# Hybrid decoder step on Trainium2: small loads on another queue, modulation in pairs on four column groups, h behind each pair

## The chip, the cores and the metric

The kernel runs on one core of a Trainium2 chip. The metric is the device time of one execution in microseconds (us), as the median of several runs. Times inside the kernel are given in us from the start of the profiled span. The engines are named as in the profile: PE is TensorE (matmuls and transposes), PEld its weight loads, DVE VectorE, ACT ScalarE, POOL GpSimd, SP SyncE, which issues nearly all DMAs.

## What is computed

One layer of a hybrid decoder for a prompt (1024 tokens of 1024 channels) and eight single-token samples. The change touches only the head of it:

```python
shift, scale, gate = jnp.split(c @ ada_w + ada_b, 3, axis=-1)
h = x * (1.0 + scale[:, None]) + shift[:, None]
...
aq, af, ai, az, bx, bz, cq, ckv, cg, cz, mg = jnp.split(h @ w_in, splits, axis=-1)
```

c has 9 rows (8 samples, 1 prompt). ada_w is 1024 x 3072 in float32, so shift and scale together read 8 MB of weights for very little arithmetic. h is then the input of every projection of the layer; the first of them is the attention query (cq, 512 columns). Everything after that (three mixers, their gates, the output projection, a LayerNorm) is left as it is.

## The kernel before

Each engine has its own instruction stream; they meet at semaphores. Work is written out by hand in each stream in the order in which it runs, so an instruction that waits holds up everything behind it on its engine.

*Loads (SP, from L624).* SP issues the rows of c, the constants const_g, then twelve small tensors (seven into `prmr`, two into `cstr`, two into `posr`, one into `xs`), then eight blocks of ada_w (`adw`, 1 MB each, 256 columns, four buffers: block i of 4 to 7 waits until block i-4 has been used), with the first four token tiles of x (`xin`, 512 KB each) between blocks 0 to 3 and three halves of the query weights (`w_raw`, 512 KB each) behind blocks 4, 5 and 6. Then come the other four token tiles, the constants const_c (after all eight blocks are used) and the fourth half of the query weights. Blocks 0 to 3 are the shift, 4 to 7 the scale.

*Conditioning (PE L1045 to L1065, DVE L2134 to L2149).* PE waits until all small loads are in (one semaphore), turns them, and DVE copies the columns out (`ct` is c turned). Then for each block PE multiplies the 9 columns of `ct` with 256 columns of the block over eight steps of k, each product in one column group (partitions 0 to 8) of a PSUM bank; DVE copies the 9 x 256 result to `mod_rows`; PE turns it to columns one block later. When all eight blocks are turned, DVE adds the bias and 1 for the scale, in two instructions over all sixteen 128-channel groups.

*h (PE L1084, ACT L1729, DVE L2159 and L2160).* For each half hf of the prompt (4 tiles, 512 tokens) and each of the eight channel groups d, PE turns four 128 x 128 tiles of x into a PSUM bank (`x_columns`), ACT multiplies and adds (`hraw`), DVE writes the rounded high part (cast) and the rest (tensor_tensor) of h. Four PSUM banks and four hraw buffers are passed round. ACT starts only when the modulation of all channels is there. PE issues the eight x_columns of the first half and four of the second, then waits for the first half of h (`h_ready` 1).

*Query weights (POOL L910, L911).* For each half of a weight unit POOL writes the high part (cast) and the rest; `half_split` counts the halves. Units 0 and 1, two halves each, are the query weights.

*First projection (PE L1030, L1019, L1084, L1102, L1107).* PE waits for all four split halves, then goes over t = 0 to 8: t = 0 are the samples (`project_samples`: four column groups side by side), t = 1 to 8 the token tiles, each with two units of 24 matmuls (8 steps of k by three products of high and low parts). The other four x_columns of the second half of the prompt stand in pairs behind t = 0 and t = 1. From t = 2 on the rotated query of tile t-1 is turned (`transpose_q`), which needs ACT's copy and DVE's rotation of it; ACT's copy of tile 1 waits for the second half of h (`h_ready` 2). The loads and splits of all later weights wait on counts that PE, POOL and the later stages give, not on the clock.

Of the kernel before, what the change touches and what calls it, by code (L numbers as in the profile page):

```python
# [27 lines left out]
P = 128  # L28
# [244 lines left out]
def layer_program(nc, ctx, a, o):  # L273
# [80 lines left out]
    MODR = sb("mod_rows", O_F + 16384, [2 * D], parts=9)  # L354
# [255 lines left out]

    block = ctx.enter_context(nc.Block())
# [3 lines left out]
    def _(sp):  # L615
# [10 lines left out]
        r = 0  # L626
        for n in ("ada_b", "a_norm_g", "b_conv_w", "b_conv_b", "b_gate_a_b", "b_gate_x_b", "b_lambda"):
            src = a[n]
            src = (src[0] if len(src.shape) == 2 else src[0].rearrange("w c -> (w c)")).rearrange("(j p) -> j p", p=P)
            sp.dma_start(PRMR[r:r + src.shape[0], :], src).then_inc(ld["g"], 16)  # L630
            r += src.shape[0]
        sp.dma_start(CSTR[0:24, :], a["state_conv"][0].rearrange("b w c -> (b w) c")).then_inc(ld["g"], 16)
        sp.dma_start(CSTR[24:32, :], a["state_rglru"][0]).then_inc(ld["g"], 16)
        for h in range(2):
            sp.dma_start(POSR[:, h, :], a["c_cmp_pos"][0].rearrange("c j d -> (c j) d")).then_inc(ld["g"], 16)
        sp.dma_start(XS, a["x_sample"].rearrange("b t d -> (b t) d")).then_inc(ld["x"], 16)
# [25 lines left out]
        for i in range(8):  # L662
            if i >= 4:
                sp.wait_ge(e("ada_used"), i - 3)
            sp.dma_start(ADW[:, i % 4], adv[:, :, 256 * i:256 * i + 256]).then_inc(adw_in[i % 4], 16)
            if i < 4:
                sp.dma_start(XIN[:, i], xv[:, i]).then_inc(ld["x"], 16)
            elif i < 7:
                load_half((i - 4) // 2, (i - 4) % 2)
# [4 lines left out]
        load_half(1, 1)  # L674
# [333 lines left out]
    def _(pe):  # L1008
# [45 lines left out]
        def modulation(i):  # L1054
            pe.wait_ge(adw_in[i % 4], 16 * (i // 4 + 1))
            if i >= 2:
                pe.wait_ge(e("mod_row"), i - 1)
            for k in range(8):
                last = mm(ps[0:9, 4 + i % 2, 0:256], lhsT=CT[:, k, :], rhs=ADW[:, i % 4, k, :], start=(k == 0), stop=(k == 7))
            last.then_inc(e("ada_used"), 1)  # L1060

        def modulation_columns(i):
# [5 lines left out]
        for i in range(8):  # L1068
            modulation(i)
            if i:  # L1070
                modulation_columns(i - 1)
# [1675 lines left out]
```

## Time and profile before

| what | value |
| --- | --- |
| time before, median of 3 runs (lowest to highest) | 1681.45 us (1680.3 to 1682.37) |
| the profiled execution's own time | 1684.96 us |
| its span in the trace | 1683.2 us |
| mean granted TensorE clock | 0.976 |
| PE busy | 1548.0 us (92%) |
| PEld busy | 1371.5 us (81%) |
| DVE busy | 871.7 us (52%) |
| ACT busy | 563.8 us (33%) |
| POOL busy | 472.4 us (28%) |
| DMA queue q1 (SP's) | 127.19 MB |

Busy times are totals over the span; they overlap. The first of the page's 40 slices (42 us each) has a PE busy share of six tenths and 297 GB/s of DMA traffic, the highest of all slices; the second has seven tenths. From the third on PE is at nine tenths or so in most of the slices. A clock of 1.00 in a view is TensorE's full clock (2.4 GHz), 0.50 the lower level (1.2 GHz).

### The profile page before, as it was taken

The numbers are of one execution on the slowest core, as the hardware profiler recorded it, in microseconds if no ns is written. First come the engines' busy times: TensorE is split into PE (matmuls) and PEld (weight loads), VectorE is DVE, ScalarE is ACT, GpSimd is POOL, SyncE is SP. The second block draws the span as 40 slices with busy tenths as digits, with TensorE's granted clock in tenths as the row PEclk, the third lists the DMA queues.
The fourth block names the chain that finished last, engine by engine and source line by source line (L and its number), as shares of the span: only waits on it lengthen the run. The fifth ranks groups of instructions, "written<-read, shape, count | busy, mean of one in ns | idle before, by whom it ended". The sixth has DMA issues, their size and how long they took to land.

```text
span 1683.2 us, 34452 instructions
## 1 busy us (share of the span) xinstructions
PE 1548.0 (92%) x14100; PEld 1371.5 (81%) x14100; DVE 871.7 (52%) x1525; ACT 563.8 (33%) x1128; POOL 472.4 (28%) x461
## 2 busy tenths in 40 slices
PE   6799989989998999999989998999899998999997
PEld 2699976666666888888869998889798887999997
DVE  1652357666652333332333257667763475457578
ACT  0312235545451332323212234646342665001100
POOL 1103101000003112111131257677672141234500
PEclk9999989999999999999989999999999998999999
DMA  9422120000006344343234311212032020644422
GB/s 297 141 71 64 28 89 1 1 1 2 1 12 165 102 116 128 114 118 114 68 99 128 107 44 41 65 40 79 26 121 63 27 67 15 213 163 153 150 88 78
DMA packets 136847, 143.14 MB, mean 85 GB/s; under 512 B 17110, under 2 KB 126706, under 8 KB 135922
## 3 DMA queue, kind: packets, MB, share of 16 engines
q1 hardware_dynamic: 127698, 127.19, 24.7%
q10 hardware_dynamic: 8992, 13.74, 2.3%
q8 instruction: 112, 1.84, 0.4%
q14 instruction: 45, 0.37, 0.1%
HBM read 115.62 MB, written 29.40 MB: 86 GB/s over the span
## 4 chain that ended last, share of the span: by engine, by line
PE 51%; DVE 7%; ACT 6%; issue 2%; POOL 1%; DMA 1%; SPq 0%; POOLq 0%; ACTq 0%; DVEq 0%
PE ps L1019 41%; PE ps L1338 2%; DVE xq L2501 1%; ACT xq L1995 1%; PE ps L1351 1%; PE ps L1030 1%; PE ps L1538 1%; ACT srw L1912 1%; PE ps L1634 1%; ACT L1892 1%; DVE sel L2385 0%; PE ps L1545 0%; DMA w_raw<-in_w_out 0%; DVE att L2518 0%; PE ps L1552 0%
## 5 line engine op out<-in xcount | busy, mean ns | idle before, releaser
L1019 PE MATMUL ps<-w_hi,h_hi 128*128 128x256 f32 x704 | 203.4, 289 | 4.5 <-DVE csr L2412 1.6
L1019 PE MATMUL ps<-h_hi,w_hi 128*128 128x344 f32 x600 | 201.3, 335 | 6.0 <-POOL w_lo L911 2.9
L1019 PE MATMUL ps<-w_lo,h_hi 128*128 128x256 f32 x704 | 199.1, 283 | 1.2 <-issue 1.2
L1019 PE MATMUL ps<-w_hi,h_lo 128*128 128x256 f32 x704 | 198.7, 282 | 0.0
L1019 PE MATMUL ps<-h_lo,w_hi 128*128 128x344 f32 x600 | 195.2, 325 | 0.0
L1019 PE MATMUL ps<-h_hi,w_lo 128*128 128x344 f32 x600 | 194.6, 324 | 0.0
L1019 PE MATMUL ps<-h_hi,wg_hi 128*128 128x344 f32 x432 | 145.4, 337 | 16.9 <-ACT gate_stage L1866 15.5
L910 POOL CAST w_hi<-w_raw 128x1024 fp32r<-128x1024 f32 (+1 forms) x48 | 54.5, 1136 | 329.2 <-DMA w_raw<-in_w_in 140.4
L1019 PEld LDWEIGHTS ps<-w_hi,h_hi 128*128 128x128 f32 x704 | 133.9, 190 | 6.9 <-DVE csr L2412 1.9
L1019 PE MATMUL ps<-h_lo,wg_hi 128*128 128x344 f32 x432 | 139.4, 323 | 0.0
L1019 PE MATMUL ps<-h_hi,wg_lo 128*128 128x344 f32 x432 | 139.1, 322 | 0.0
L1019 PEld LDWEIGHTS ps<-w_lo,h_hi 128*128 128x128 f32 x704 | 133.9, 190 | 1.7 <-issue 1.7
L1019 PEld LDWEIGHTS ps<-w_hi,h_lo 128*128 128x128 f32 x704 | 133.9, 190 | 0.0
L1019 PEld LDWEIGHTS ps<-h_hi,w_hi 128*128 128x128 f32 x600 | 116.7, 194 | 9.1 <-POOL w_lo L911 3.6
L911 POOL TENSOR_TENSOR w_lo<-w_raw,w_hi 128x1024 fp32r<-128x1024 f32 (+1 forms) x48 | 116.4, 2426 | 3.8
L1019 PEld LDWEIGHTS ps<-h_lo,w_hi 128*128 128x128 f32 x600 | 116.0, 193 | 0.7 <-issue 0.2
L1019 PEld LDWEIGHTS ps<-h_hi,w_lo 128*128 128x128 f32 x600 | 115.9, 193 | 0.0
L921 POOL TENSOR_TENSOR qt<-qt,to 128x512 f32<-128x512 f32 x16 | 20.3, 1267 | 317.0 <-DVE to L2314 317.0
L1019 PEld LDWEIGHTS ps<-h_hi,wg_hi 128*128 128x128 f32 x432 | 82.4, 191 | 31.1 <-ACT gate_stage L1866 18.0
L1815 ACT ACTIVATE pr<-ps,nm 128x640 f32<-128x640 f32 (+7 forms) x128 | 88.4, 697 | 38.2 <-DVE nm L2274 32.0
L2501 DVE TENSOR_TENSOR xq<-xq,aq 128x128 f32<-128x128 f32 x112 | 81.5, 728 | 19.5 <-ACT xq L1995 14.9
L1866 ACT ACTIVATE gate_stage<-ps 128x344 f32<-128x344 f32 x54 | 24.7, 457 | 199.3 <-PE ps L1019 196.9
(463 smaller groups left out, 3569.2 us busy)
## 6 DMA issues: line engine op xcount, KB each, us to landing
w_raw<-in_w_in SPq DMA_DIRECT2D x46, 512.0 KB, 4.8
sgm<-gate_spill SPq DMA_DIRECT2D x22, 516.0 KB, 5.9
gate_spill<-gate_stage ACTq DMA_DIRECT2D x54, 172.0 KB, 2.0
w_raw<-in_w_in SPq DMA_DIRECT2D x34, 256.0 KB, 4.3
adw<-in_ada_w SPq DMA_DIRECT2D x8, 1024.0 KB, 11.5
pgc<-in_cache_nsa_kv SPq DMA_DIRECT2D x64, 128.0 KB, 2.8
pg<-in_cache_nsa_kv SPq DMA_DIRECT2D x64, 128.0 KB
w_raw<-in_w_branch SPq DMA_DIRECT2D x12, 512.0 KB, 5.5
```

What stands on the lines that cost most here:

```text
L910: st(nc.gpsimd.tensor_copy(hi[:, k, 0:width], raw))
L911: st.fire(nc.gpsimd.tensor_tensor(lo[:, k, 0:width], raw, hi[:, k, 0:width].bitcast(F32), SUB), half_split)
L921: st(nc.gpsimd.tensor_tensor(d3, d3, TO[:, i % 2, :].rearrange("p (a c) -> p a c", a=4), ADD), e("to_added"))
L1019: last = mm(out, lhsT=l, rhs=r, start=(first and i == 0 and j == 0), stop=(final and i == n - 1 and j == 2), skip_group_check=joint)
L1030: last = mm(ps[32 * g:32 * g + 8, b, 0:cols], lhsT=HS[:, k, :], rhs=wslot(units[c // 256])[x].bitcast(F32)[:, k, c % 256:c % 256 + cols], ...
L1338: last = mm(ps[half, bank + q, P * j:P * j + P], lhsT=buf[:, s, j, 256 * par + c:256 * par + c + 64], rhs=ID, start=True, stop=True)
L1351: last = mm(ps[:, 3, P * c:P * c + P], lhsT=W1S[:, c, j].rearrange("p x o -> p (x o)"), rhs=CMT[:, c, :, j, :], start=(j == 0), stop=(j == 7))
L1538: mm(ps[s0:s0 + m, 5, s0 + m:s0 + 2 * m], lhsT=XQ[:, q % 2, i, c0:c0 + m], rhs=XQ[:, q % 2, i, c0 + m:c0 + 2 * m], start=True, stop=True)
L1634: last = mm(ps[:, 3 + b, 0:CH], lhsT=GWB[:, (j - 1) % 2, x, :], rhs=BU[:, (j - 1) % 2, CH * c:CH * c + CH], start=True, stop=True)
L1815: st.fire(A(PR[:, u % 2, P * n * g:P * n * g + P * n], src, ACT.Exp, bias=NM[:, 4 * (u % 2) + g:4 * (u % 2) + g + 1], scale=-1.0, accum_ou ...
L1866: st(A(GST[:, s], ps[:, 1, 0:CH], ACT.Tanh, scale=0.5), gate_free)
L2501: st(tt(xv, xv, qv, MUL))
```

## The change

The eight blocks are taken in the order MODS = (0, 4, 1, 5, 2, 6, 3, 7), so that two successive blocks give shift and scale of the same two channel groups. Each block's product is spread over four column groups of 64 columns. `modulation_columns` writes pair p to PSUM bank 6 or 7 by turns, and DVE completes each pair on its own (`mod_columns`). ACT's h rows wait for their pair only; x_columns of the first half are placed between the modulation blocks 4 to 7 on PE, and DVE's h rows likewise. The twelve small loads are issued by ACT. The third query half is loaded after block 7 instead of behind block 6, and the fourth right behind it, before tiles 4 to 7 of x. PE begins the projection with unit 0 of tiles 1 to 3, for which the first two split halves are enough, with all eight x_columns of the second half in pairs between the products and behind the samples; the samples follow, then unit 1 of tiles 1 to 3. `mod_rows` lies elsewhere in SBUF.

```diff
--- before.py
+++ after.py
...
-    MODR = sb("mod_rows", O_F + 16384, [2 * D], parts=9)
+    MODR = sb("mod_rows", O_CS, [2 * D], parts=9)
...
+    MODS = (0, 4, 1, 5, 2, 6, 3, 7)
+
...
@@ -623,17 +625,6 @@
         for k, src in ((0, a["c_sample"]), (8, a["c_prompt"])):
             sp.dma_start(C9[k:k + src.shape[0], :], src).then_inc(ld["g"], 16)
         sp.dma_start(G, const_g).then_inc(ld["g"], 16)
-        r = 0
-        for n in ("ada_b", "a_norm_g", "b_conv_w", "b_conv_b", "b_gate_a_b", "b_gate_x_b", "b_lambda"):
...
-        sp.dma_start(XS, a["x_sample"].rearrange("b t d -> (b t) d")).then_inc(ld["x"], 16)
         adv = a["ada_w"][0].rearrange("(k p) n -> p k n", p=P)
         xv = a["x_prompt"][0].rearrange("(t p) d -> p t d", p=P)
         half = [0]
@@ -659,19 +650,19 @@
             for hf in range(UNITS[u][2]):
                 load_half(u, hf)
 
-        for i in range(8):
-            if i >= 4:
-                sp.wait_ge(e("ada_used"), i - 3)
-            sp.dma_start(ADW[:, i % 4], adv[:, :, 256 * i:256 * i + 256]).then_inc(adw_in[i % 4], 16)
-            if i < 4:
-                sp.dma_start(XIN[:, i], xv[:, i]).then_inc(ld["x"], 16)
-            elif i < 7:
-                load_half((i - 4) // 2, (i - 4) % 2)
+        for n, i in enumerate(MODS):
+            if n >= 4:
+                sp.wait_ge(e("ada_used"), n - 3)
+            sp.dma_start(ADW[:, n % 4], adv[:, :, 256 * i:256 * i + 256]).then_inc(adw_in[n % 4], 16)
+            if n < 4:
+                sp.dma_start(XIN[:, n], xv[:, n]).then_inc(ld["x"], 16)
+            elif n < 6:
+                load_half(0, n - 4)
+        load_unit(1)
         for i in range(4, 8):
             sp.dma_start(XIN[:, i], xv[:, i]).then_inc(ld["x2"], 16)
         sp.wait_ge(e("ada_used"), 8)
         sp.dma_start(CC, const_c).then_inc(ld["cc"], 16)
-        load_half(1, 1)
         sp.wait_ge(act3.full, 16)
         for i in range(4):
             sp.dma_start(ADG[:, i], adv[:, :, 2 * D + 256 * i:2 * D + 256 * i + 256]).then_inc(adw_in[i], 16)
@@ -1051,31 +1042,23 @@
         last.then_inc(e("cols_psum"), 1)
         pe.wait_ge(e("ct_ready"), 1)
 
-        def modulation(i):
-            pe.wait_ge(adw_in[i % 4], 16 * (i // 4 + 1))
-            if i >= 2:
-                pe.wait_ge(e("mod_row"), i - 1)
+        def modulation(n):
+            pe.wait_ge(adw_in[n % 4], 16 * (n // 4 + 1))
+            if n >= 2:
+                pe.wait_ge(e("mod_row"), n - 1)
             for k in range(8):
-                last = mm(ps[0:9, 4 + i % 2, 0:256], lhsT=CT[:, k, :], rhs=ADW[:, i % 4, k, :], start=(k == 0), stop=(k == 7))
+                for g in range(4):
+                    last = mm(ps[32 * g:32 * g + 9, 4 + n % 2, 0:64], lhsT=CT[:, k, :], rhs=ADW[:, n % 4, k, 64 * g:64 * g + 64],
+                              start=(k == 0), stop=(k == 7))
             last.then_inc(e("ada_used"), 1)
 
-        def modulation_columns(i):
-            pe.wait_ge(e("mod_row"), i + 1)
-            for j in (2 * i, 2 * i + 1):
-                last = nc.tensor.transpose(ps[:, 6, 9 * j:9 * j + 9], MODR[:, P * j:P * j + P], ID[0:9, 0:9])
+        def modulation_columns(n):
+            pe.wait_ge(e("mod_row"), n + 1)
+            if n >= 4:
+                pe.wait_ge(e("mod_ready"), n // 2 - 1)
+            for j in (2 * MODS[n], 2 * MODS[n] + 1):
+                last = nc.tensor.transpose(ps[:, 6 + n // 2 % 2, 9 * j:9 * j + 9], MODR[:, P * j:P * j + P], ID[0:9, 0:9])
             last.then_inc(e("cols_psum"), 1)
-
-        for i in range(8):
-            modulation(i)
-            if i:
-                modulation_columns(i - 1)
-        modulation_columns(7)
-
-        pe.wait_ge(ld["x"], 5 * 16)
-        for d in range(8):
-            dc = slice(P * d, P * d + P)
-            last = nc.tensor.transpose(ps[:, 7, 320 + 8 * d:328 + 8 * d], XS[:, dc], ID[0:8, 0:8])
-        last.then_inc(e("cols_psum"), 1)
 
         def x_columns(hf, d):
 
@@ -1084,12 +1067,36 @@
                 last = nc.tensor.transpose(ps[:, b, P * t:P * t + P], XIN[:, 4 * hf + t, P * d:P * d + P], ID)
             last.then_inc(act3.full, 1)
 
+        modulation(0)
+        modulation(1)
+        modulation_columns(0)
+        modulation(2)
+        modulation_columns(1)
+        modulation(3)
+        modulation_columns(2)
+        modulation_columns(3)
+        pe.wait_ge(ld["x"], 5 * 16)
+        pe.wait_ge(e("mod_ready"), 1)
         for d in range(8):
-            x_columns(0, d)
-        pe.wait_ge(ld["x2"], 4 * 16)
-        pe.wait_ge(hraw_ring.free, 1)
-        for d in range(4):
-            x_columns(1, d)
+            dc = slice(P * d, P * d + P)
+            last = nc.tensor.transpose(ps[:, 6, 320 + 8 * d:328 + 8 * d], XS[:, dc], ID[0:8, 0:8])
+        last.then_inc(e("cols_psum"), 1)
+        x_columns(0, 0)
+        x_columns(0, 1)
+        modulation(4)
+        x_columns(0, 2)
+        modulation(5)
+        modulation_columns(4)
+        x_columns(0, 3)
+        modulation_columns(5)
+        modulation(6)
+        x_columns(0, 4)
+        x_columns(0, 5)
+        modulation(7)
+        modulation_columns(6)
+        modulation_columns(7)
+        x_columns(0, 6)
+        x_columns(0, 7)
         pe.wait_ge(e("h_ready"), 1)
 
         def tok_cols(t):
@@ -1107,23 +1114,37 @@
                 last = nc.tensor.transpose(ps[:, 6 + b, P * i:P * i + P], QRTOK[:, P * i:P * i + P], ID)
             last.then_inc(tr.full, 1)
 
+        def query(b, t, half):
+
+            return split_product(ps[:, b, 256 * half:256 * half + 256], wslot(half), H, range(8), slice(0, 256), tok_cols(t), False)
+
+        weights(0)
+        first = [p1.acquire(pe) for t in range(4)]
+        for t in range(1, 4):
+            query(first[t], t, 0)
+            if t == 1:
+                pe.wait_ge(ld["x2"], 4 * 16)
+                pe.wait_ge(e("mod_ready"), 5)
+            x_columns(1, 2 * t - 2)
+            x_columns(1, 2 * t - 1)
         weights(1)
         for t in range(9):
             if t == 2:
                 drain(act3)
             if t == 5:
                 pe.wait_ge(e("h_ready"), 2)
-            b = p1.acquire(pe)
             if t == 0:
-                last = project_samples(b, 0, 1)
+                last = project_samples(first[0], 0, 1)
+            elif t < 4:
+                last = query(first[t], t, 1)
             else:
+                b = p1.acquire(pe)
                 for half in range(2):
-                    last = split_product(ps[:, b, 256 * half:256 * half + 256], wslot(half), H, range(8),
-                                         slice(0, 256), tok_cols(t), False)
+                    last = query(b, t, half)
             last.then_inc(p1.full, 1)
-            if t < 2:
-                x_columns(1, 4 + 2 * t)
-                x_columns(1, 5 + 2 * t)
+            if t == 0:
+                x_columns(1, 6)
+                x_columns(1, 7)
             if t >= 2:
                 transpose_q(t - 1)
         pe.wait_ge(p1.full, 9)
@@ -1716,14 +1737,27 @@
             for g in range(4):
                 st(A(dst[:, cols * g:cols * g + cols], ps[32 * g:32 * g + 8, b, 0:cols], CP), sem_ if g == 3 else None)
 
+        r = 0
+        for n in ("ada_b", "a_norm_g", "b_conv_w", "b_conv_b", "b_gate_a_b", "b_gate_x_b", "b_lambda"):
+            src = a[n]
+            src = (src[0] if len(src.shape) == 2 else src[0].rearrange("w c -> (w c)")).rearrange("(j p) -> j p", p=P)
+            act.dma_start(PRMR[r:r + src.shape[0], :], src).then_inc(ld["g"], 16)
+            r += src.shape[0]
+        act.dma_start(CSTR[0:24, :], a["state_conv"][0].rearrange("b w c -> (b w) c")).then_inc(ld["g"], 16)
+        act.dma_start(CSTR[24:32, :], a["state_rglru"][0]).then_inc(ld["g"], 16)
+        for h in range(2):
+            act.dma_start(POSR[:, h, :], a["c_cmp_pos"][0].rearrange("c j d -> (c j) d")).then_inc(ld["g"], 16)
+        act.dma_start(XS, a["x_sample"].rearrange("b t d -> (b t) d")).then_inc(ld["x"], 16)
+
         act.wait_ge(e("ct_ready"), 1)
         st(A(LN[:, 16:20], PRM[:, 56:60], ACT.Abs))
         st(A(LN[:, 16:20], LN[:, 16:20], ACT.Exp, scale=-1.0))
         st(A(LN[:, 16:20], LN[:, 16:20], ACT.Ln, bias=1.0), e("lam_ln"))
 
-        act.wait_ge(e("mod_ready"), 1)
         def h_rows(hf, d):
 
+            if hf == 0 and d % 2 == 0:
+                act.wait_ge(e("mod_ready"), d // 2 + 1)
             s = hraw_ring.acquire(act)
             b = act3.take(act) + 4 * hf
             st(A(HRAW[:, s], ps[:, b, :], ACT.Identity, bias=MOD[:, d, 8:9], scale=MOD[:, 8 + d, 8:9]), act3.free)
@@ -2141,24 +2175,53 @@
         st(V.tensor_scalar_mul(C8[:, 0:4], LN[:, 20:24], -LRU_C))
         st(V.tensor_scalar_mul(C8[:, 4:8], LN[:, 20:24], LRU_C), e("prm8_ready"))
         st(V.tensor_scalar_mul(PRM[:, 24:28], PRM[:, 24:28], 0.25))
-        for i in range(8):
-            v.wait_ge(e("ada_used"), i + 1)
-            st(cp(MODR[:, 256 * i:256 * i + 256], ps[0:9, 4 + i % 2, 0:256]), e("mod_row"))
-        v.wait_ge(e("cols_psum"), 9)
-        st(tt(MOD[:, 0:16, :], ps[:, 6, 0:144].rearrange("p (j c) -> p j c", c=9), bc(PRM[:, 0:16].unsqueeze(2), [P, 16, 9]), ADD))
-        st(V.tensor_scalar_add(MOD[:, 8:16, :], MOD[:, 8:16, :], 1.0), e("mod_ready"))
-        v.wait_ge(e("cols_psum"), 10)
-        st(tt(HS, ps[:, 7, 320:384].rearrange("p (d b) -> p d b", d=8), MOD[:, 8:16, 0:8], MUL))
+        def mod_row(n):
+            v.wait_ge(e("ada_used"), n + 1)
+            for g in range(4):
+                c = 256 * MODS[n] + 64 * g
+                st(cp(MODR[:, c:c + 64], ps[32 * g:32 * g + 9, 4 + n % 2, 0:64]), e("mod_row") if g == 3 else None)
+
+        def mod_columns(p):
+            v.wait_ge(e("cols_psum"), (3, 5, 8, 10)[p])
+            d2 = slice(2 * p, 2 * p + 2)
+            st(tt(MOD.rearrange("p (x d) c -> p x d c", x=2)[:, :, d2], ps[:, 6 + p % 2, 0:144].rearrange("p (x d c) -> p x d c", x=2, c=9)[:, :, d2],
+                  bc(PRM[:, 0:16].rearrange("p (x d) -> p x d", x=2)[:, :, d2].unsqueeze(3), [P, 2, 2, 9]), ADD))
+            st(V.tensor_scalar_add(MOD[:, 8 + 2 * p:10 + 2 * p, :], MOD[:, 8 + 2 * p:10 + 2 * p, :], 1.0), e("mod_ready"))
+
+        def h_rows(hf, d):
+            hc = slice(NS + 512 * hf, NS + 512 * hf + 512)
+            s = hraw_ring.take(v)
+            st(cp(H[0][:, d, hc], HRAW[:, s]))
+            st(tt(H[1][:, d, hc], HRAW[:, s], Hf[0][:, d, hc], SUB), hraw_ring.free)
+
+        mod_row(0)
+        mod_row(1)
+        mod_row(2)
+        mod_columns(0)
+        mod_row(3)
+        mod_columns(1)
+        h_rows(0, 0)
+        h_rows(0, 1)
+        mod_row(4)
+        h_rows(0, 2)
+        mod_row(5)
+        h_rows(0, 3)
+        mod_columns(2)
+        h_rows(0, 4)
+        mod_row(6)
+        h_rows(0, 5)
+        mod_row(7)
+        mod_columns(3)
+        h_rows(0, 6)
+        h_rows(0, 7)
+        st.mark(e("h_ready"))
+        st(tt(HS, ps[:, 6, 320:384].rearrange("p (d b) -> p d b", d=8), MOD[:, 8:16, 0:8], MUL))
         st(tt(HS, HS, MOD[:, 0:8, 0:8], ADD))
         st(cp(H[0][:, :, 0:8], HS))
-        st(tt(H[1][:, :, 0:8], HS, Hf[0][:, :, 0:8], SUB))
-        for hf in range(2):
-            hc = slice(NS + 512 * hf, NS + 512 * hf + 512)
-            for d in range(8):
-                s = hraw_ring.take(v)
-                st(cp(H[0][:, d, hc], HRAW[:, s]))
-                st(tt(H[1][:, d, hc], HRAW[:, s], Hf[0][:, d, hc], SUB), hraw_ring.free)
-            st.mark(e("h_ready"))
+        st(tt(H[1][:, :, 0:8], HS, Hf[0][:, :, 0:8], SUB), e("mod_ready"))
+        for d in range(8):
+            h_rows(1, d)
+        st.mark(e("h_ready"))
 
 
         def rope(dst, src, tab, n, sem_, parts=P):
```

## Rows read from the trace of the kernel before

**Rows 1.** The page: the chain by engine; ada issues (count, KB each, us to landing)
```profile
PE 51%; DVE 7%; ACT 6%; issue 2%; POOL 1%; DMA 1%; SPq 0%; POOLq 0%; ACTq 0%; DVEq 0%
...
adw<-in_ada_w SPq DMA_DIRECT2D x8, 1024.0 KB, 11.5
```

**Rows 2.** Stretches: busy us (count) of PE, PEld, DVE, ACT, POOL; PEclk; DMA; GB/s
```profile
20.00:30.00 10.00, 9.18 (x45) 3.70 (x43) 1.23 (x3) 0.00 (x0) 0.00 (x0) 1.00 1.07 362
```

**Rows 3.** SP's DMA issues in order of time: start, length, line, tile
```profile
1.89 0.39 SPq L630 DMA_DIRECT2D prmr<-in_ada_b  x1
...
6.82 0.41 SPq L665 DMA_DIRECT2D adw<-in_ada_w  x1
...
18.34 0.43 SPq L665 DMA_DIRECT2D adw<-in_ada_w  x1
```

**Rows 4.** PE in order of time, 0 to 50 us; [idle before <- releaser]
```profile
7.70 0.36 PE L1045 MATMUL ps<-const_g,prmr 60*128 60x60 f32 x1 [7.70 <-DMA posr<-in_c_cmp_pos]
...
12.27 8.43 PE L1059 MATMUL ps<-adw,ct 128*9 128x256 f32 x32 [2.55 <-DMA adw<-in_ada_w]
...
39.81 3.62 PE L1059 MATMUL ps<-adw,ct 128*9 128x256 f32 x16 [2.09 <-DMA adw<-in_ada_w]
...
44.30 3.62 PE L1059 MATMUL ps<-adw,ct 128*9 128x256 f32 x16 [0.65 <-DMA adw<-in_ada_w]
```

**Rows 5.** POOL in order of time: the third half of the query weights
```profile
41.32 1.04 POOL L910 CAST w_hi<-w_raw 128x1024 fp32r<-128x1024 f32 x1 [1.06 <-DMA w_raw<-in_w_in]
42.44 2.34 POOL L911 TENSOR_TENSOR w_lo<-w_raw,w_hi 128x1024 fp32r<-128x1024 f32 x1
```

**Rows 6.** DVE and ACT in order of time: last block to first h
```profile
48.03 0.41 DVE L2146 COPY mod_rows<-ps 9x256 f32<-9x256 f32 x1 [4.08 <-PE ps L1059]
...
49.23 0.20 DVE L2149 TENSOR_SCALAR mod<-mod 128x72 f32<-128x72 f32 x1
...
53.66 0.78 ACT L1729 ACTIVATE hraw<-ps,mod 128x512 f32<-128x512 f32 x1 [0.19 <-ACT hraw L1729]
```

**Rows 7.** DVE and POOL in order of time, fourth weight half beside h
```profile
53.28 0.43 DVE L2159 CAST h_hi<-hraw 128x512 fp32r<-128x512 f32 x1
53.74 0.69 DVE L2160 TENSOR_TENSOR h_lo<-hraw,h_hi 128x512 fp32r<-128x512 f32 x1
...
55.41 2.40 POOL L911 TENSOR_TENSOR w_lo<-w_raw,w_hi 128x1024 fp32r<-128x1024 f32 x1
55.65 2.72 DVE L2160 TENSOR_TENSOR h_lo<-hraw,h_hi 128x512 fp32r<-128x512 f32 x1
```

**Rows 8.** PE, ACT and DVE in order of time, samples to tile 3 of the projection
```profile
63.23 0.61 PE L1030 MATMUL ps<-w_hi,h_samples 128*8 128x128 f32 x8 [3.03 <-DVEq L152]
...
68.30 1.09 PE L1084 MATMUL ps<-const_g,xin 128*128 128x128 f32 x8
69.14 0.36 PE L1019 MATMUL ps<-w_hi,h_hi 128*128 128x256 f32 x1
...
79.06 0.60 ACT L1749 ACTIVATE qtok<-ps 128x512 f32<-128x512 f32 x1 [0.40 <-DVEq L152]
...
82.58 0.29 DVE L2174 TENSOR_TENSOR qrtok<-rta,rtb 128x128 f32<-128x128 f32 x1
...
83.98 0.36 PE L1019 MATMUL ps<-w_hi,h_hi 128*128 128x256 f32 x1
...
89.75 0.60 PE L1102 MATMUL ps<-const_g,qtok 128*128 128x128 f32 x4
```

**Rows 9.** Stretches of 1 us of PE alone: us, busy (count), PEclk, DMA, GB/s
```profile
60.00:61.00 1.00, 0.20 (x1) 0.50 0.06 16
...
66.00:67.00 1.00, 1.00 (x39) 0.87 0.00 0
```

**Rows 10.** PE in order of time: four column groups of 64 columns, first and last
```profile
140.58 0.30 PE L1030 MATMUL ps<-w_hi,h_samples 128*8 128x64 f32 x8
...
142.26 0.29 PE L1030 MATMUL ps<-w_lo,h_samples 128*8 128x64 f32 x8
```

More of the change, by code:

```diff
@@ L625, in _ @@
         sp.dma_start(G, const_g).then_inc(ld["g"], 16)
-        r = 0
-        for n in ("ada_b", "a_norm_g", "b_conv_w", "b_conv_b", "b_gate_a_b", "b_gate_x_b", "b_lambda"):
[L628 to L635, printed above, removed]
-        sp.dma_start(XS, a["x_sample"].rearrange("b t d -> (b t) d")).then_inc(ld["x"], 16)
         adv = a["ada_w"][0].rearrange("(k p) n -> p k n", p=P)
```

## The prediction

> **What bounds the kernel now.** I read the page's chain first: over the whole span PE holds 51% of it and DMA 1% [rows 1]. That is an average of a long PE-bound body, and it says nothing of the head, where the change lies. So I read stretches of 10 us next. From 20 to 30 us the DMA engines are busy all the time (share 1.07) and move 362 GB/s, while PE is busy 9.18 of 10 us [rows 2]: both near their limit, and the chain in order of time must say which of them sets the pace. What the change is worth is how much earlier PE reaches the body; that gain is kept if the later loads and splits wait for counts only, as they do.
>
> Then I followed the head in order of time. SP issues the small loads from 1.89 us and the first ada block at 6.82 [rows 3]. PE starts on the blocks at 12.27 and on the last at 44.30, released by the DMA each time, and the wait is longest for the seventh, 2.09 us at 39.81 [rows 4]. So the loads set the pace, and ending the modulation sooner is a matter of bytes and their start; making its matmuls shorter saves only the last block's. Behind the last block stands a serial tail: 44.30 to 63.23, 18.9 us, in which all sixteen channel groups are modulated at once and eight h rows go through ACT and DVE before the first product of the projection starts [rows 4, 8].
>
> I fix two marks. T0 is the time at which the first half of h is there: 63.2 before (PE's samples start at 63.23) [rows 8]. E is the end of tile 3 with both sets of transposes behind it: its products end at 89.75, and eight transposes take 69.14 - 68.30 = 0.84 us, so E is 90.6 before [rows 8]. Behind E both kernels issue the same work.
>
> **Start of the loads.** With the twelve small loads on ACT's queue, the first block is issued where the first small one stood: 1.89 instead of 6.82, so 4.93 us sooner [rows 3]. The small tensors (some 0.15 MB) now share the stream; at 362 GB/s that is 0.4 us back. The third query half (0.52 MB) no longer stands ahead of the last block. POOL got that half at 41.32, 1.5 us after the seventh block's 39.81 [rows 4, 5], so the last block gains 1.5. It lands at 44.30 - 4.93 + 0.4 - 1.5 = 38.3.
>
> PE must not be late for that. The small loads landed at 7.70, a little over 1 us after the last was issued, and `ct` was ready before 12.27 [rows 3, 4]. Issued by ACT from about 0.8 us on they should be there at 6.5 to 9, and the first block would be multiplied at about 10. SP reaches the fifth block, which waits for that, at 18.34 - 4.93 = 13.4 [rows 3], and a block lands a median 11.5 us behind its issue [rows 1], so the stream runs dry only if `ct` comes after some 20 us.
>
> A rule speaks to this place. In the Trainium skill, DMA: Bandwidth & Descriptors, section Issuing engines are not separate DMA queues, loads issued on several engines run on the same DMA engines and interleave, and only the issue time is saved. By that rule the 4.9 us of issue are all that this edit brings and the small loads have to share with the blocks; no row here shows two busy queues together. If the small ones waited for the whole first 6 MB, it would be the second rival below.
>
> **From the last block to h.** *Modulation.* A block's 8 k steps take 3.62 us now [rows 4]. Sixteen k steps on four column groups of 64 columns went from 140.58 to 142.26, so 0.112 each [rows 10]: 8 of them with their drain are 1.1 us at full clock. But PE will be idle most of the time from 10 to 49 us. Around 60:61 us, after a stretch in which it waited for ACT and DVE, the granted clock was 0.50, the 1.2 GHz level, and came back in the slice 66:67 under dense work [rows 9]. So I take 2.0 us (bounds 1.1 and 2.2): done at 40.3.
> *Rows and columns.* Four copies of 9 x 64 replace one of 0.41 for 9 x 256 [rows 6]; between 0.10 (a quarter) and 0.41 each, I take 0.24, near the 0.20 of a 128 x 72 operation [rows 6]: 1.0 us, 41.3. Turning and the first DVE instruction of the pair: 0.8, 42.1. The seven other sets of copies, and the extra waits on PE and DVE, lie in the loads' time.
> *A lock with POOL.* The change puts both halves of unit 1 behind the last block: landing at 39.8 and 41.3, each is worth 1.04 + 0.08 + 2.34 = 3.46 us of POOL [rows 5]. POOL is then busy from 39.8 to 46.8 without a break, exactly beside the tail. Before, one such half met h: DVE's 0.69 us operation took 2.72 when it was issued 0.24 after POOL's 2.40, and ended 0.56 after it [rows 7]. So DVE gets one instruction with two SBUF operands (or a fast copy) through per POOL instruction. I apply that: the instruction that adds 1 is held to 43.3; ACT's two h rows of 0.78 with 0.19 between [rows 6] end at 44.2 and 45.2; the first cast is caught by POOL's last instruction (44.4 to 46.8) and ends at about 46.9; then 0.69, 0.43, 0.69 [rows 7] with gaps of 0.04: T0 = 48.9.
> Without the lock, from 42.1: 0.25, 1.75 of ACT, 0.13, then 1.2 of DVE behind ACT's second row: T0 = 45.4. With both DVE rows held twice, T0 = 50.5.
>
> **From h to E.** Before, E - T0 = 90.6 - 63.2 = 27.4. After, PE does: unit 0 of tiles 1 to 3; four pairs of x_columns; the samples; unit 1. A unit of 24 matmuls is (89.75 - 83.98)/2 = 2.88 [rows 8]; a pair of x_columns 0.84, with waits 0.9; the samples took 68.30 - 63.23 = 5.07 with 1.5 us lost to the low clock, so 3.5 [rows 8, 9]. The low clock costs the same 1.5 again, now in the first units. So unit 1 of tile 1 ends at T0 + 1.5 + 4 x 2.88 + 4 x 0.9 + 3.5 = T0 + 20.1. ACT's copy starts there and the chain from it to the end of DVE's rotation is 82.87 - 79.06 = 3.8 us [rows 8]. Tile 2's unit ends at T0 + 23.0, so PE stalls about 1 us until T0 + 24.0. Turning 0.8, unit 1 of tile 3 2.88: 27.7; but the next copy and rotation, 24.4 + 3.9, are later at 28.3; turning 0.8: E = T0 + 29.1. The interleaving thus gives back 1.7 us: two pairs of x_columns moved behind T0 (before, four x_columns of the second half ran ahead of it) and short tiles that don't cover the rotation. The second tiles of x land by about 47 (all eight blocks, 8 x tiles and four halves at 362 GB/s from about 4 us), so nothing waits for them.
>
> **Sum.** E moves from 90.6 to 48.9 + 29.1 = 78.0, that is -12.6. The profiled execution spent 1683.2 us in its span and 1.8 around it, and the latter stays: its own time becomes 1684.96 - 12.6 = 1672.4. It is 3.5 above the median of the runs, so against that I forecast 1681.45 - 12.6 = 1668.9, rounded to 1669.
>
> **Rivals.**
> *No lock* (20%). If POOL's splits fall beside DVE's PSUM copies instead, or the halves land a little later, T0 = 45.4 and the gain is 12.6 + 3.5 = 16.1: 1665.4. For it: 0.3 us decides which DVE instruction is caught. Against: POOL has 7 us of work in a tail of 10.
> *Small loads late* (17%). Queued beside 6 MB of blocks and x, `ct` comes at 21 instead of 10. The fifth block is then issued at 22.5 instead of 13.4; it lands at about 22.5 + 2.4 + 2.9 (its 1 MB) = 27.8 against 25.3. This 2.5 us, and about 1 more for catching up, goes to T0: 1669 + 3.5 = 1672.5. For it: 12 loads of small rows on a queue whose engines are saturated from 9 us on. Against: they are issued before most of the blocks.
> *Given back later* (10%). E moves, but something behind it doesn't: half of the gain stays, 1675.2. For it: the chain holds 49% that is not PE [rows 1]. Against: all of it waits on counts given by PE, POOL and the stages, none on time, and the DMA moves its bytes in 1% of the chain [rows 1].
> *Slower* (3%). SP now waits for the first split before it issues x tiles 4 to 7. If that split is late, PE stands in front of the x_columns behind its first unit, at T0 + 4.4 = 53.3, with all else queued behind. From a landing of 53.3 on each us costs one; it is slower than before by over 0.2% from 53.3 + 12.6 + 3.4 = 69.3, say 1686 at 70. They are due at 47, so it needs 22 us of delay; the first query half should land some 1.5 us behind the fourth block, at about 26, and its split of 3.5 us is over at 30.
> My forecast has 50%, between 1666.5 and 1671.5.
>
> **Range and chances.** From the no-lock case with 1.5 us of run to run and clock below it, to the given-back case: 1664 to 1675.5. A difference of 0.2%, 3.4 us, is about what a measurement of this kernel tells from no change. All cases but the slow one are below 1678.1; I leave 4% for within 0.2%, 3% for slower, 93% for faster.
>
> **What would show it.** First ada block issued at 1.9; last one's matmuls at 38 (later: small loads or stream); matmuls of that block 1.1 or 2.0 us (clock); POOL's casts and subtractions of w_hi and w_lo from 40 to 47 with DVE instructions on h of over 1.5 us beside them (none: no lock); first projection product at 49; one gap of 1 us ahead of the first transposes of the query; a granted clock near 0.5 between 15 and 50 us. Wrong altogether if PE's first projection product is later than 57, or if E moves by 12 and the total by less than 8.

## The result, and the profile after

The changed kernel takes 1675.66 us (median of 14 runs, 1671.63 to 1679.69) against 1681.43 us for the kernel before in the same sessions: a ratio of 0.9964, with a 95% interval from 0.9955 to 0.9973. It is 5.8 us faster by the medians (0.36%), where 12.6 were forecast, and at 1675.7 it lies just outside the stated range of 1664 to 1675.5. The profiled execution took 1675.99 us, its span 1674.2.

The loads came as forecast. SP's issues and PE in order of time, of the changed kernel (start, length, engine, line, out<-in; the idle time before and its releaser in brackets); the rows of before are [rows 3] and [rows 4]:

```profile
1.89 0.43 SPq L656 DMA_DIRECT2D adw<-in_ada_w  x1
...
10.76 0.36 PE L1036 MATMUL ps<-const_g,prmr 60*128 60x60 f32 x1 [10.76 <-DMA posr<-in_c_cmp_pos]
...
15.92 0.38 SPq L656 DMA_DIRECT2D adw<-in_ada_w  x1
...
21.99 1.90 PE L1051 MATMUL ps<-adw,ct 128*9 128x64 f32 x64 [1.42 <-DMA adw<-in_ada_w]
...
38.50 0.38 PE L1060 MATMUL ps<-const_g,mod_rows 9*128 9x9 f32 x2 [3.45 <-DVE mod_rows L2182]
38.80 1.90 PE L1051 MATMUL ps<-adw,ct 128*9 128x64 f32 x64
40.63 1.87 PE L1067 MATMUL ps<-const_g,xin 128*128 128x128 f32 x8
42.43 1.08 PE L1051 MATMUL ps<-adw,ct 128*9 128x64 f32 x64
...
50.01 1.97 PE L1067 MATMUL ps<-const_g,xin 128*128 128x128 f32 x8
54.62 0.58 PE L1010 MATMUL ps<-w_hi,h_hi 128*128 128x256 f32 x1 [2.65 <-DVEq L152]
```

The first block is issued at 1.89 instead of 6.82. The fourth is still released by the DMA (21.99). But the seventh, at 38.80, is not: PE had been waiting 3.45 us for DVE's copy of modulation rows, needed by the transposes that stand ahead of it. The eighth is finished at 43.5, and the first product of the projection, T0 in the prediction's sum, comes at 54.62: 8.6 us sooner than before, not 14.3. The end of tile 3, E in the prediction, comes at 84.2 (the first product behind its transposes starts at 84.21): 6.4 us sooner, not 12.6.

DVE and POOL in the same stretch say why (same columns; for before see [rows 5] to [rows 7]):

```profile
28.96 2.42 POOL L902 TENSOR_TENSOR w_lo<-w_raw,w_hi 128x1024 fp32r<-128x1024 f32 x1
29.19 2.73 DVE L2195 TENSOR_TENSOR h_lo<-hraw,h_hi 128x512 fp32r<-128x512 f32 x1
...
34.09 2.34 POOL L902 TENSOR_TENSOR w_lo<-w_raw,w_hi 128x1024 fp32r<-128x1024 f32 x1
34.16 2.55 DVE L2194 CAST h_hi<-hraw 128x512 fp32r<-128x512 f32 x1
36.74 0.69 DVE L2195 TENSOR_TENSOR h_lo<-hraw,h_hi 128x512 fp32r<-128x512 f32 x1
37.47 0.97 DVE L2182 COPY mod_rows<-ps 9x64 f32<-9x64 f32 x4
...
41.34 2.35 POOL L902 TENSOR_TENSOR w_lo<-w_raw,w_hi 128x1024 fp32r<-128x1024 f32 x1
42.81 1.18 DVE L2194 CAST h_hi<-hraw 128x512 fp32r<-128x512 f32 x1 [2.74 <-ACTq L152]
43.64 1.24 POOL L901 CAST w_hi<-w_raw 128x1024 fp32r<-128x1024 f32 x1
44.02 1.41 DVE L2195 TENSOR_TENSOR h_lo<-hraw,h_hi 128x512 fp32r<-128x512 f32 x1
44.96 2.66 POOL L902 TENSOR_TENSOR w_lo<-w_raw,w_hi 128x1024 fp32r<-128x1024 f32 x1
45.46 0.97 DVE L2182 COPY mod_rows<-ps 9x64 f32<-9x64 f32 x4
46.46 1.44 DVE L2194 CAST h_hi<-hraw 128x512 fp32r<-128x512 f32 x1
47.94 0.69 DVE L2195 TENSOR_TENSOR h_lo<-hraw,h_hi 128x512 fp32r<-128x512 f32 x1
48.66 0.98 DVE L2182 COPY mod_rows<-ps 9x64 f32<-9x64 f32 x4
```

POOL's subtraction of the first half of the weights (28.96 to 31.38) holds h row 0: 2.73 us for a 0.69 us operation. The second half's (34.09 to 36.43) holds the cast of h row 2, and behind that in DVE's queue stand the rest of h 2 and the copy of rows 5 (37.47). PE waits for that copy in front of the seventh block. Later h rows 4 and 5 run beside the splits of unit 1, and the copy of the last rows, which could have started at 43.5, stands behind them until 48.66.

What lies behind the query projection was left as it is, and the changed kernel reaches it earlier. The first split that waits for the end of the query projection starts at:

```profile
116.56 0.61 POOL L901 CAST w_hi<-w_raw 128x512 fp32r<-128x512 f32 x1 [68.94 <-PEq L1151]
```

It was 122.87 before. I use this start as the mark M for all runs below: its shift of 6.3 us, from one trace, is close to the 5.8 by the medians, and it does not contain the jitter of the later stages. In the profiled pair that jitter was large: the spans differ by 9.0 us, of which 2.7 arose behind M. The runs below were made in three later sessions, in which the kernel before had medians of 1683.07 us (no split, rows first, split late, small loads on SP), 1681.82 (both edits, the part alone, one column group, copies first) and 1683.11 (x_columns early), against 1681.43 above. Shifts of medians across sessions are uncertain by as much; M is free of that, but it is one trace each.

### The profile page after: what moved, and what is told of

The parts are those of the page before. It is cut to its first block, busy times and chain, and to the rows that moved or that the text cites. A ratio compares the mean times of both kernels' runs of the same rounds, so it can differ in the third digit from the quotient of the medians.

```text
span 1674.2 us, 35259 instructions
## 1 busy us (share of the span) xinstructions
PE 1533.2 (92%) x14484; PEld 1374.5 (82%) x14484; DVE 880.8 (53%) x1555; ACT 563.9 (34%) x1128; POOL 473.1 (28%) x461
## 4 chain that ended last, share of the span: by engine, by line
PE 51%; DVE 8%; ACT 6%; issue 2%; POOL 1%; DMA 0%; SPq 0%; DVEq 0%; ACTq 0%; PEldq 0%; POOLq 0%
PE ps L1010 40%; PE ps L1359 2%; DVE xq L2564 2%; ACT xq L2029 1%; PE ps L1372 1%; PE ps L1021 1%; DVE att L2581 1%; PE ps L1559 1%; ACT srw L1946 1%; ACT L1926 1%; PE ps L1655 1%; DVE sel L2448 0%; PE ps L1566 0%; POOL w_lo L902 0%; PE ps L1400 0%
## 5 line engine op out<-in xcount | busy, mean ns | idle before, releaser
L1010 PE MATMUL ps<-h_hi,wg_hi 128*128 128x344 f32 x432 | 145.1, 336 | 16.4 <-ACT gate_stage L1900 15.5
L2564 DVE TENSOR_TENSOR xq<-xq,aq 128x128 f32<-128x128 f32 x112 | 81.7, 729 | 19.4 <-ACT xq L2029 14.8
```

The lines of the kernel that those rows point to most:

```text
L1010: last = mm(out, lhsT=l, rhs=r, start=(first and i == 0 and j == 0), stop=(final and i == n - 1 and j == 2), skip_group_check=joint)
L2564: st(tt(xv, xv, qv, MUL))
```

## The experiments

Theory L says that in the changed kernel DVE's queue sets the pace of the head: h rows, some held by POOL's splits, stand in order ahead of short copies that PE waits for. Its rival P says that PE's own order, its clock and the landing of the blocks do. The shifts are against the changed kernel unless said otherwise.

**No split by POOL in the head.** ScalarE copies the high part; the low part of the query weights is left at zero, so the subtraction for units 0 and 1 is not computed. GpSimd sets that low part to zero from 0.7 to 8.3 us, before the first block is multiplied (13.89).

```diff
+            if u < 2:
+                n[0] += 1
+                return
             pool.wait_ge(raw_in[s], arrived[s])
...
+        for i in range(2):
+            st(nc.gpsimd.memset(WS[i][1].bitcast(F32), 0.0))
+            st(nc.gpsimd.tensor_copy(WS[i][1], WS[i][1].bitcast(F32)))
...
+            st(A(WS[n // 2][0][:, 4 * (n % 2):4 * (n % 2) + 4, :], RAW[:, n % 3], CP), half_split)
```

> The changed kernel, but GpSimd splits none of the four query-weight halves: ScalarE copies each half into the high part behind h rows 2, 3, 5 and 7, and the low part is left at zero (so the subtraction for units 0 and 1 is left out of the computation). Theory L (in the changed kernel DVE's h rows are held by GpSimd's splits, and the copies of the last modulation rows stand behind them in DVE's order): the first projection product, at 54.6 us now, moves to 49 to 50, the end of tile 3 from 84.2 to about 79, the median by about -5 us. Rival P (PE's order, its low clock and the landing of the blocks set the pace, the lock is beside it): first product at 53 or later, median within 1.5 us of the changed kernel.

Measured: first product at 48.97, M at 110.40 (-6.2), median 1666.68 against 1675.66. The spans of the two traces differ by 6.2 as well; why the medians differ by 2.8 more is not known. Rows of DVE and PE from its timeline:

```profile
28.74 0.69 DVE L2210 TENSOR_TENSOR h_lo<-hraw,h_hi 128x512 fp32r<-128x512 f32 x1
...
35.65 1.90 PE L1057 MATMUL ps<-adw,ct 128*9 128x64 f32 x64 [1.16 <-DMA adw<-in_ada_w]
...
39.19 1.08 PE L1057 MATMUL ps<-adw,ct 128*9 128x64 f32 x64
...
43.02 0.97 DVE L2197 COPY mod_rows<-ps 9x64 f32<-9x64 f32 x4
...
48.97 0.58 PE L1016 MATMUL ps<-w_hi,h_hi 128*128 128x256 f32 x1 [2.64 <-DVEq L152]
```

The held operation is back to 0.69, the seventh block is again released by its load (35.65 instead of 38.80), and the first product moves by 5.65. P, which had 53 or later, falls. The lock costs 5.65 us of the head. But the run shows a second thing: even with no lock at all T0 is 49.0, where the prediction's no-lock case had 45.4. The last block was done at 40.3 (39.19 + 1.08), its copy began at 43.02, behind h rows 4 and 5. The order alone costs 2.7 us. The other 0.9 us lie in the tail itself: 5.95 us from that copy to the first product, where the no-lock case had 5.1. ACT, with the last pair's modulation ready at 44.94, started its h row at 45.60 only, as the x_columns for it stand behind those columns in PE's order.

**DVE's order at the end.** Copies of rows 6 and 7 ahead of h rows 4 and 5:

```diff
         mod_columns(2)
-        h_rows(0, 4)
         mod_row(6)
-        h_rows(0, 5)
         mod_row(7)
         mod_columns(3)
+        h_rows(0, 4)
+        h_rows(0, 5)
```

> The changed kernel with DVE's order changed only: the copies of modulation rows 6 and 7 and the last pair's columns ahead of h rows 4 and 5. Theory L: the last rows are copied at 44 instead of 48.7, but h rows 4 and 5 now meet GpSimd's last two instructions and are worked off behind them, so four h rows stand in the tail: first product at about 52.1 instead of 54.6, median about -2.5 us. Rival P (PE's order sets the pace): no change, within 1 us. Third possibility: the four rows in the tail cost as much as the copies gain, 54 to 55.

Measured: first product at 51.88, M at 113.64 (-2.9). The median, 1674.92, moved by only 0.7, with six runs from 1669.38 to 1676.45; against the kernel before of its own session it is 8.2 us lower, where the change as made is 5.8 lower, so 2.4 apart. The head is settled by the trace; the total is in line with it within that spread. The expectation had h rows 4 and 5 meet GpSimd's last two instructions. They did not: it was the addition of 1 to the scale, an instruction with one SBUF operand, that was held, as I had forecast for it in the changed kernel, and the h rows came behind it (its timeline, POOL and DVE):

```profile
44.64 2.35 POOL L902 TENSOR_TENSOR w_lo<-w_raw,w_hi 128x1024 fp32r<-128x1024 f32 x1
45.47 1.55 DVE L2189 TENSOR_SCALAR mod<-mod 128x18 f32<-128x18 f32 x1
```

**Unit 1's split behind the first half of h.**

```diff
+            elif u == 1 and hf == 0:
+                pool.wait_ge(e("h_ready"), 1)
```

> The changed kernel with GpSimd's split of unit 1 (third and fourth half) waiting for the first half of h. Theory L: h rows 4 and 5 take 1.2 us each instead of 2.6 and 2.2, first product at about 52.1 instead of 54.6; the splits now lie beside the second half's h rows, which costs up to 1 us until the end of tile 3; median -1.5 to -2.5 us. Rival P: first product unchanged at 54 to 55, median 0 to +2 us.

Measured: first product at 52.08, M at 113.67 (-2.9), median 1673.45 (-2.2). h rows 4 and 5 are 1.2 us each again. The splits that now run from 52.09 hold DVE's small operations for the samples (2.39 us for a cast of 0.20), which PE needs only later: nothing was given back. DVE's rows:

```profile
42.73 0.43 DVE L2196 CAST h_hi<-hraw 128x512 fp32r<-128x512 f32 x1 [2.73 <-ACTq L152]
43.20 0.69 DVE L2197 TENSOR_TENSOR h_lo<-hraw,h_hi 128x512 fp32r<-128x512 f32 x1
...
53.24 2.39 DVE L2222 CAST h_hi<-h_samples 128x64 fp32r<-128x64 f32 x1
```

**Both**, on the changed kernel.

> Both of the last two single edits on the changed kernel: modulation rows 6 and 7 copied ahead of h rows 4 and 5, and unit 1's split behind the first half of h. Theory L (DVE's queue in order, stretched by GpSimd's lock): after the last copy at 44.8 nothing holds DVE, four h rows of 1.19 us follow from 45.7: first product at 50.5 (54.6 in the changed kernel, 51.9 and 52.1 with one edit alone). If the two edits bring the same 2.6 us twice over (rival), it stays at 51.9. Median about -4 us against the changed kernel by theory L.

Measured: first product at 50.54, M at 113.03 (-3.5), median 1673.44 (-2.2). T0 fell to the forecast, four h rows at 1.19 us behind the last copy. Alone the two edits bring 2.7 and 2.5 us of T0, together 4.1: they share 1.2 us, and each cures a part of its own. The median moved less than the 4 us that were forecast. M gained 0.6 us less than T0, since PE ran at the low clock for longer behind the first product (granted clock 0.50 in all of 50 to 56 us, in the changed kernel in all of 54 to 59): the first unit took 5.29 us (50.54 to 55.83) where it takes 5.04 in the changed kernel (54.62 to 59.66), and from the first pair of x_columns to the second it took 4.04 (55.83 to 59.87) against 3.73 (59.66 to 63.39).

**Small loads back on SP**, ahead of the first block, all else as changed.

> The changed kernel with the twelve small loads back on SP ahead of the first block. Theory L (all the chain of the head follows the loads of blocks and weights): every landing is 4.9 us later, less what the small loads now gain by having the DMA engines to themselves (nothing on the chain): first product at 59 to 59.5 instead of 54.6, median +5 us. Rival S (the small loads' own landing, 10.8 us now and 7.7 when they stand on SP, delays the first blocks and the chain hangs on that): first product at 55 to 56.5, median +1 to +2 us.

Measured: first product at 58.62 (+4.0), M at 121.04 (+4.5), median 1680.87 (+5.2). That is 0.4 us below theory L's 59 to 59.5 and far from rival S's 55 to 56.5. The blocks set the pace for DVE too, so in this kernel the start of the loads is worth 4 to 4.5 us. PE's row of the first block, in the same columns:

```profile
12.26 1.90 PE L1062 MATMUL ps<-adw,ct 128*9 128x64 f32 x64 [2.56 <-DMA adw<-in_ada_w]
```

**The same part alone**, in the kernel before.

> The kernel before with one part of the change alone: the twelve small loads issued by ScalarE. If the loads set the pace, as the prediction had it, the last block's matmuls start 4.9 us earlier, at 39.4, and the projection's first product at 58.3 instead of 63.2: median -5 us. Rival: the blocks start at 14.0 instead of 12.3, since the small loads land later on ScalarE's queue, and at 4.2 us a block PE needs until 43.4 for the last: 44.3 becomes 43.4, first product 62.3, median -1 us.

Measured: first product at 61.59 (before: 63.23), M at 122.18 (before: 122.87), median 1680.37 against 1681.82 for the kernel before in that session, ratio 0.9987 (0.9973 to 1.0). So the part that is worth 4 to 4.5 us in the changed kernel is worth 0.7 to 1.6 alone. PE's blocks in its timeline:

```profile
14.55 9.12 PE L1048 MATMUL ps<-adw,ct 128*9 128x256 f32 x32 [1.16 <-DVE ct L2138]
23.60 0.28 PE L1054 MATMUL ps<-const_g,mod_rows 9*128 9x9 f32 x2
23.82 3.62 PE L1048 MATMUL ps<-adw,ct 128*9 128x256 f32 x16
...
42.66 3.62 PE L1048 MATMUL ps<-adw,ct 128*9 128x256 f32 x16
```

No block behind the second waits for a load any more: PE takes 3.77 us a block (23.82 to 42.66, five blocks) and has become the bound. The rival's reason held, with 42.7 for the last block where it said 43.4. Nor had the loads released every block in the kernel before, as I had read it: the second block follows the first without a wait (one row, 12.27, in [rows 4]), and so does the third:

```profile
20.85 3.62 PE L1059 MATMUL ps<-adw,ct 128*9 128x256 f32 x16
```

PE had little room there. In the changed kernel a block takes 1.1 to 1.9 us. That this is what lets it use the earlier loads is argued and not shown, since the two kernels differ in more, and the next run speaks against it in part.

**One column group**, in the changed kernel.

> The changed kernel with each block's product in one column group of 256 again (and one copy of 9 x 256 to mod_rows). If the four groups are worth what their shorter matmuls save on the last block (1.6 to 2.6 us), the first product comes at 56 to 57 and the median rises by about 2 us. Theory L: DVE sets the last copy, one copy of 0.41 replaces four of 0.97 in all, and PE's longer blocks (3.62) end the last at 47 to 48: first product at 53.5 to 54.8, median within 1 us of the changed kernel.

Measured: first product at 55.88 (+1.3), M at 118.03 (+1.5), median 1678.32 (+2.7). Neither theory's number was met. The last block was multiplied from 45.45 to 49.07, but its copy began only at 51.04, still behind h rows 4 and 5 and the copy of rows 6, as theory L has it; h row 4 itself waited for the columns of pair 2, whose addition of 1 (45.29, 1.97 us) was held by POOL until 47.26:

```profile
45.29 1.97 DVE L2186 TENSOR_SCALAR mod<-mod 128x18 f32<-128x18 f32 x1
...
51.04 0.41 DVE L2179 COPY mod_rows<-ps 9x256 f32<-9x256 f32 x1
```

So the four groups are worth 1.3 us here, less than their matmuls save: they cost DVE 0.56 us a block (0.97 against 0.41 for the copies). With one group and early loads the first product comes 2.7 us sooner than with four groups and late loads (55.88 against 58.62), so this kernel has use for the early loads even without the four groups. One group with late loads was not run; how the gain divides between the two parts stays open.

**Copies first throughout, and unit 1's split late.** What the single edits point to: the copies that PE waits for go ahead of the h rows that the splits can hold, all but h row 0.

```diff
         mod_columns(1)
         h_rows(0, 0)
+        mod_row(4)
+        mod_row(5)
+        mod_columns(2)
         h_rows(0, 1)
-        mod_row(4)
         h_rows(0, 2)
-        mod_row(5)
         h_rows(0, 3)
-        mod_columns(2)
+        mod_row(6)
         h_rows(0, 4)
-        mod_row(6)
-        h_rows(0, 5)
         mod_row(7)
         mod_columns(3)
+        h_rows(0, 5)
```

> The changed kernel with unit 1's split behind the first half of h and DVE's order changed throughout, so that each copy of modulation rows (PSUM source, not held by GpSimd) goes ahead of the h rows that GpSimd can hold: h 0, rows 4, rows 5, columns of pair 2, h 1, 2, 3, rows 6, h 4, rows 7, columns of pair 3, h 5, 6, 7. Theory L: block 6 is multiplied on landing (35.7 instead of 38.8), last copy ends at 42.2 instead of 49.6, first product at 46.5 to 47.5, median -7 us against the changed kernel. Rival: loads and PE's order are the next bound right behind and nothing below 50 is reached.

Measured: first product at 47.43, M at 109.28 (-7.3), median 1669.75 (-5.9), ratio to the kernel before 0.9930 (0.9915 to 0.9944). The rival's bound of 50 is passed. DVE's copies and PE in its timeline:

```profile
31.99 1.99 DVE L2184 COPY mod_rows<-ps 9x64 f32<-9x64 f32 x8
...
35.76 1.90 PE L1053 MATMUL ps<-adw,ct 128*9 128x64 f32 x64 [1.44 <-DMA adw<-in_ada_w]
...
41.92 0.97 DVE L2184 COPY mod_rows<-ps 9x64 f32<-9x64 f32 x4
...
47.43 0.58 PE L1012 MATMUL ps<-w_hi,h_hi 128*128 128x256 f32 x1 [3.17 <-DVEq L152]
```

Eight copies in a row from 31.99 take 0.25 each, as the four do elsewhere, although POOL's cast and subtraction of the second half (32.63 to 36.09) run beside the later of them: no copy out of PSUM was held, here or in the head of any other run. The Trainium skill, SBUF — State Buffer, section Who interferes with whom, says that the pair of ports that DVE and GpSimd share goes to whoever starts first for the whole instruction, and names copies, casts and tensor_scalar, where they run in a two-port mode, and tensor_tensor with both inputs in SBUF as the ones that meet GpSimd there. The traces agree: all held rows shown here are of these kinds, and no copy from PSUM is among them.

**One pair of x_columns back ahead of the first product**, in the last kernel; the other three pairs stand behind the units of tiles 1 to 3, and none behind the samples.

```diff
         x_columns(0, 7)
+        pe.wait_ge(ld["x2"], 4 * 16)
+        x_columns(1, 0)
+        x_columns(1, 1)
         pe.wait_ge(e("h_ready"), 1)
...
-            if t == 0:
-                x_columns(1, 6)
-                x_columns(1, 7)
```

> The last kernel (copies first, unit 1's split late) with two of the second half's eight x_columns put back ahead of the wait for the first half of h, where PE is idle, and none behind the samples. If the first-product-to-tile-3 stretch is what the prediction's sum says (each pair of x_columns behind the first product costs 0.9 us), first product stays at 47.4 and the split of unit 2 starts 0.9 to 1.4 us earlier than 109.3; median about -1 us against the last kernel. Rival: tiles 4 to 7 of x land too late for it (they are issued behind both halves of unit 1), PE waits for them and the first product slips by as much as is gained.

Measured: first product at 48.41 (+1.0 against the last kernel), M at 108.37 (-0.9), median 1668.35 (-1.4), ratio to the kernel before 0.9912 (0.9896 to 0.9928). Both theories hold in part, as PE's timeline shows:

```profile
38.79 1.08 PE L1053 MATMUL ps<-adw,ct 128*9 128x64 f32 x64 [0.91 <-DMA adw<-in_ada_w]
...
46.80 1.97 PE L1069 MATMUL ps<-const_g,xin 128*128 128x128 f32 x8 [1.71 <-DMA xin<-in_x_prompt]
48.41 0.56 PE L1012 MATMUL ps<-w_hi,h_hi 128*128 128x256 f32 x1
```

The tiles of x land at 46.80 and PE does wait for them, which delays the first product; the work taken out from behind it is worth more. This is the fastest complete version: 14.8 us below the kernel before of its session (1683.11), and 7.3 below the change as made (1675.66). The row at 38.79 also shows when the last block lands in this kernel.

Against the kernel before, of its trace and of the run's own session, M and the median moved by -0.7 and -1.4 (small loads alone) up to -14.5 and -14.8 (this one). In eight of the nine runs the two agree within 1.6 us; the exception is the run without the split, -12.5 and -16.4.

## Why the prediction was wrong

Right: that the loads pace the kernel before from the fourth block on and would come earlier, and that what is gained until the end of the query projection stays. The last block lands at 38.8, forecast 38.3; that is the row of the last run, as in the changed kernel PE comes too late to show it. But the changed kernel's last two blocks no longer follow their loads. From the first product to the end of tile 3 and its transposes it takes 29.6 us (54.62 to 84.2), forecast 29.1, with the stall of 0.94 us in front of the first transposes of the query where 1 was forecast (PE's timeline, changed kernel):

```profile
79.85 0.66 PE L1114 MATMUL ps<-const_g,qrtok 128*128 128x128 f32 x4 [0.94 <-DVE qrtok L2237]
```

Right too that POOL's lock would decide, in kind and in the price of one collision (2.73 and 2.55 us here, 2.72 in [rows 7]).

The step that failed is this sentence of the part from the last block to h: "The seven other sets of copies, and the extra waits on PE and DVE, lie in the loads' time." They don't. I applied the lock only to the two h rows of the last pair, and took all that DVE has before them as done. In its queue the copies of rows 5, 6 and 7 stand behind h rows 2, 4 and 5, and these were held. By the prediction's own sum:

- the last block's product ends at 43.5 instead of 40.3 (+3.2): the seventh waited for the copy of rows 5, held behind h row 2, so the last starts some 3.6 us behind its landing, which was 0.5 late, while its matmuls took 1.08 us and not 2.0;
- its copy starts at 48.66 instead of at once (+5.1), behind h rows 4 and 5 and the copy of rows 6;
- from the copy's start to the first product it takes 5.96 instead of 8.6 us (-2.6), since POOL had finished at 47.6 and the last pair met nothing.

Together +5.7, which is the distance from 48.9 to 54.6; with the 0.5 us from T0 to E it makes the 6.2 us by which E missed. The first experiment splits T0 otherwise: 5.65 of the lock, and 2.7 of order that would be there without any lock, which my no-lock case (T0 = 45.4) missed for the same reason. The lock that I did price, 3.5 us on the last pair, was not there: that the sum had a lock in it at all brought it nearer to the result by luck.

Mis-sized, without effect on the time: the small loads landed at 10.76 (forecast 6.5 to 9), and the fifth block was issued at 15.92 (13.4), which the queue of blocks ahead of it covered as forecast. The rival of late small loads had `ct` at 21; it came at 13.9, and by the fourth block (21.99) PE waited for a load again. The rival that something is given back later forecast almost the right time, 1675.2, for a wrong reason: E moved by 6.4 us and M by 6.3, so behind E nothing was.

## What to carry to other kernels

When work of two kinds is interleaved on one in-order engine, follow each short instruction that another engine waits for through everything that stands ahead of it, at its held length, from the first collision on and not only in the tail. Put such copies first: DVE's copies out of PSUM were never held by GpSimd's splits, its SBUF casts, subtractions and additions of 1 were, by up to 2.2 us each (2.39 for a cast of 0.20). And price the parts of a change together: the earlier loads were worth 4 to 4.5 us in the changed kernel and 0.7 to 1.6 in the kernel before, where PE became the bound.

## What the runs showed of the hardware

Small loads issued by ScalarE while SP filled its queue with blocks landed later than the same loads from SP's queue ahead of the blocks, though their last issue ended sooner (6.24 against 6.78 us): PE's first transpose was released at 10.6 to 11.4 us in all nine kernels of the first kind, at 7.70 before and at 7.68 with the small loads back on SP. GpSimd can lose the race for the lock as well: its cast of the second half took 1.48 us in the changed kernel, started 0.11 us after a subtraction of DVE, against 1.04 alone (timeline of the changed kernel, in order of start):

```profile
32.42 0.69 DVE L2195 TENSOR_TENSOR h_lo<-hraw,h_hi 128x512 fp32r<-128x512 f32 x1
32.53 1.48 POOL L901 CAST w_hi<-w_raw 128x1024 fp32r<-128x1024 f32 x1 [1.15 <-DMA w_raw<-in_w_in]
```

The granted clock of TensorE was 0.50 (1.2 GHz) from 46 to 55 us of the changed kernel, where PE was busy a third of the time. The prediction expected that of 15 to 50 us, from [rows 9]; but it was 1.00 until 34 us and first fell in PE's wait of 3.45 us ahead of 38.50. A block's two lengths do not go with it: the fourth took 1.90 us (21.99) in a stretch whose granted clock was 1.00, the eighth 1.08 (42.43). Why is open. Stretches of PE in the changed kernel (us, busy, granted clock, DMA share, GB/s):

```profile
13.00:26.00 13.00, 9.26 (x271) 1.00 1.08 362
...
46.00:50.00 4.00, 0.68 (x4) 0.50 0.39 164
50.00:54.00 4.00, 1.97 (x9) 0.50 0.00 0
```
